# Moving three value units, one state load and one eviction in the mixing stretch of a fused decoder step

**Profiler page.** One profiled execution on the slowest core, in us unless ns is written; L12 is line 12 of the kernel. 1 busy time (PEld: TensorE's weight loads), 2 busy tenths in 40 slices (PEclk: granted clock), 3 DMA queues, 4 the chain that ended last, 5 costly groups with the idle time before them and its releaser, 6 DMA issues.

```text
span 1371.3 us, 31632 instructions
## 1 busy us (share of the span) xinstructions
PE 1352.8 (99%) x13342; PEld 1283.6 (94%) x13342; DVE 843.0 (61%) x946; ACT 686.7 (50%) x674; POOL 144.5 (11%) x270
## 2 busy tenths in 40 slices
PE   8999999999999999999999999999999999999999
PEld 8999999999777999999999999999887689999998
DVE  6666555567557766665566664555665587766643
ACT  6555446544327575554465553473342464665532
POOL 1000000343333000000000000003423300000000
PEclk9999999999999999999999999999999999999999
DMA  8556555788897555555555555558879945555553
GB/s 285 184 183 208 171 174 182 238 290 291 272 328 259 182 157 184 184 179 170 173 185 184 182 167 179 179 174 264 289 247 325 337 153 164 184 181 173 168 184 97
DMA packets 241292, 284.87 MB, mean 208 GB/s; under 512 B 8144, under 2 KB 223808, under 8 KB 241184
## 3 DMA queue, kind: packets, MB, share of 16 engines
q1 hardware_dynamic: 219600, 213.53, 48.6%
q0 software_dynamic: 21216, 69.49, 14.7%
q10 hardware_dynamic: 368, 0.31, 0.1%
HBM read 275.03 MB, written 8.26 MB: 207 GB/s over the span
## 4 chain that ended last, share of the span: by engine, by line
PE 89%; DVE 4%; DMA 3%; issue 2%; ACT 1%; POOLq 0%; POOL 0%; ACTq 0%; DVEq 0%
PE ps L818 26%; PE ps L820 26%; PE ps L819 26%; PE ps L992 2%; PE ps L1003 2%; PE ps L1087 2%; DMA kv<-in_cache_v 2%; PE ps L979 1%; DVE w_lo L1389 1%; ACT w_hi L538 1%; DMA kv<-in_cache_k 1%; DMA stage<-in_x_sample 1%; PE ps L1188 0%; POOLq L475 0%; PE ps L1155 0%
## 5 line engine op out<-in xcount | busy, mean ns | idle before, releaser
L818 PE MATMUL ps<-h_hi,w_hi 128*128 128x288 f32 x2112 | 617.7, 292 | 1.0 <-DVE h_lo L1416 0.7
L819 PE MATMUL ps<-h_hi,w_lo 128*128 128x288 f32 x2112 | 604.6, 286 | 0.0
L820 PE MATMUL ps<-h_lo,w_hi 128*128 128x288 f32 x2112 | 604.5, 286 | 0.0
L1389 DVE TENSOR_TENSOR w_lo<-raw,w_hi 128x2048 fp32r<-128x2048 f32 (+1 forms) x190 | 426.7, 2246 | 209.3 <-ACT w_hi L538 209.3
L538 ACT ACTIVATE w_hi<-raw 128x2048 fp32r<-128x2048 f32 (+1 forms) x190 | 355.9, 1873 | 343.6 <-PE ps L820 340.3
L818 PEld LDWEIGHTS ps<-h_hi,w_hi 128*128 128x128 f32 x2112 | 399.6, 189 | 22.4 <-issue 19.9
L819 PEld LDWEIGHTS ps<-h_hi,w_lo 128*128 128x128 f32 x2112 | 399.9, 189 | 0.6
L820 PEld LDWEIGHTS ps<-h_lo,w_hi 128*128 128x128 f32 x2112 | 399.7, 189 | 0.0
L818 PE MATMUL ps<-arena,w_hi 128*128 128x288 f32 x704 | 201.6, 286 | 0.0
L819 PE MATMUL ps<-arena,w_lo 128*128 128x288 f32 x704 | 201.4, 286 | 0.0
L820 PE MATMUL ps<-arena,w_hi 128*128 128x288 f32 x704 | 201.3, 286 | 0.0
(11 more groups left out here) (224 smaller groups left out, 1358.3 us busy)
## 6 DMA issues: line engine op xcount, KB each, us to landing
raw<-in_w_ffn SPq DMA_DIRECT2D x103, 1024.0 KB, 5.3
raw<-in_w_in SPq DMA_DIRECT2D x44, 1024.0 KB, 6.8
kv<-in_cache_k POOLq DMA_DIRECT2D x128, 256.0 KB, 4.5
kv<-in_cache_v POOLq DMA_DIRECT2D x128, 256.0 KB, 5.3
raw<-in_w_ffn SPq DMA_DIRECT2D x32, 896.0 KB, 5.1
raw<-in_w_o SPq DMA_DIRECT2D x8, 1024.0 KB, 5.2
raw<-in_w_pr SPq DMA_DIRECT2D x8, 512.0 KB, 3.9
raw<-in_w_pa SPq DMA_DIRECT2D x8, 512.0 KB, 4.9
```

The source lines that it names most:

```text
L818: pe.matmul(out, w, x, start=start, stop=False)
L819: pe.matmul(out, wl, x, start=False, stop=False)
L820: return pe.matmul(out, w, xl, start=False, stop=stop)
L1389: dve.tensor_tensor(w_lo[:, at, 0:n], raw[:, at, 0:n], w_hi[:, k % 2, 0:n].bitcast(F32), ALU.subtract)\
```

**Timings so far.**

| | before |
|---|---|
| median of three runs | 1373.63 us |
| the profiled execution | 1372.95 us |
| its span in the profile | 1371.3 us |
| TensorE busy (PE) | 1352.8 us, 99% |
| VectorE busy / ScalarE busy | 843.0 us, 61% / 686.7 us, 50% |
| granted TensorE clock in the windows of this stretch | 1.00 |
| DMA share, 345 to 365 us / 365 to 390 us / 390 to 410 us | 0.86 / 0.94 / 0.98 |
| same stretch in layer 1, 1045 to 1065 us / 1065 to 1090 us | 0.99 / 0.99 |
| slab 17 and state 1 issued (layer 0) | 349.49 us, 350.47 us |
| slab 18 and state 2 issued (layer 0) | 359.62 us, 360.03 us |
| state reads 1, 2, 3 on TensorE (layer 0) | 369.54 us, 382.11 us, 394.25 us |

**Reference program.**

```python
h = rmsnorm(x, g_mix); z = h @ w_in          # 1024 -> 5632 columns
qa, ka, va, qr, kr, vr, gr, gate_a, gate_r = split(z)
qa, ka = rmsnorm per head of qa, ka          # gains g_q, g_k
oa = block-sparse softmax attention          # prompt; sample rows over 8 cached pages of 128 each
o_r, s_new = retention(qr, kr * 128**-0.5, vr)   # sample rows: state (8, 4, 128, 128) read and rewritten
o_r = head_groupnorm(o_r) * silu(gr)
x = x + (sigmoid(gate_a) * (oa @ w_pa) + sigmoid(gate_r) * (o_r @ w_pr)) @ w_o
```

**Patch.** Value units 3 and 8 go behind the state read that followed them, and unit 10 behind the scores of the prompt's first four heads. The load of state 1 no longer waits for the transposed probabilities of the sample group, but for the use of slab 14, which is what slab 18 waits for; it stays ahead of slab 18 in the queue. On VectorE, the eviction of the second half of slab 3 (the last column of the keys) goes ahead of the query norm and the copies of the sample queries.

```diff
@@ SyncE's queue
                 load_state(0)
                 z_slab(17)
-                sp.wait_ge(sm_tr.sem, sm_tr.after(layer, 2))
+                sp.wait_ge(slab_used.sem, slab_used.after(layer, ZIN + 15))
                 load_state(1)
                 z_slab(18)
                 load_state(2)
@@ TensorE
                 quarter(14, 1, 1)
+                ret_state_read(0)
                 value_unit(3)
-                ret_state_read(0)
                 quarter(15, 0, 0)
...
                 quarter(17, 1, 0)
+                ret_state_read(3)
                 value_unit(8)
-                ret_state_read(3)
                 quarter(17, 1, 1)
...
                 quarter(18, 0, 1)
+                prompt_scores(0)
                 value_unit(10)
-                prompt_scores(0)
                 quarter(18, 1, 0)
@@ VectorE
                 z_half(3, 0)
+                z_half(3, 1)
                 qk_norm(0, G_Q)
                 dve.wait_ge(qk_done.sem, qk_done.after(layer, 1))
...
                 last.then_inc(q_blocks_done.sem, 1)
-                z_half(3, 1)
                 lo_slab(ZIN + 5)
```

**Estimate beforehand.** The prediction took TensorE, busy 99% of the span at full clock, to bound the kernel. Gains of 1.8 us at the key sums and 4.2 us from cached values sum to 6.0 us, giving 1367.6 us, range 1364.5 to 1371.5 us.

**Outcome.** The edit saved 0.56% of the run time.

| | before | after |
|---|---|---|
| median of seven runs each | 1372.6 us | 1365.42 us |
| ratio after / before | | 0.9944, 95% interval 0.9929 to 0.996 |
| span of the profiled execution | 1371.3 us | 1363.0 us |

The account below looks back on a forecast made before the run.

Parts of the forecast that it names:

- Only TensorE's idle time can be won: Whole kernel: TensorE is busy 99% of the span at full clock, so only its own idle time can be won.
- The early eviction, 1.8 us: Key sums: last key column ready about 1.7 us sooner, covering a 0.9 us TensorE stall in each layer; 1.8 us gained.
- The wait for cached values, 4.2 of 7.0 us: Value units 3, 8 and 10: later units and a later state 1 load win 4.2 us of 7.0 us in six waits.
- Part of the gain comes back at units 8 to 12: Units 8 to 12 or behind: part of the wait returns, with DMA share 0.94 to 0.99 and the bytes the same.
- State 1 too late, 1376.4 us: State 1 read: if landing took 12.2 us against about 8 us available, TensorE would stand 4.4 us per layer; about 1376.4 us.

Follow-up runs that it names:

- second comparison: The changed kernel, unaltered, run again on another chip against the kernel before: 1367.05 us, ratio 0.9941 (0.9924 to 0.9959).
- first batch: The 35 runs of the kernel before on the chip of the first four experiment kernels: median 1374.25 us.

**Why the prediction was right.**

The time was forecast at 1367.6 us, 6.0 us below 1373.63 us. It came out at 1365.42 us; the change gave 7.7 us, and 8.1 us in a second comparison. Direction and main mechanism, the removal of two kinds of idle time of TensorE, were right. Of the two terms one was too small and one too large, so the sum came out nearer than its parts; that much is luck.

**Only TensorE's idle time can be won, as it is busy 99% of the span at full clock: right of what the change did, not of the whole span.** What the edits shortened are stretches in which TensorE stood. But the mean granted clock before was 0.998: between 974.5 and 978 us it read 0.51. Among the key units of that layer the two traces differ by 2.1 us, and no edit touches them. PE's busy time fell too, from 1352.8 to 1348.8 us, in part because matmuls at half clock read as busy.

**The early eviction, 1.8 us: right in kind, too small.** It was counted as the visible stall of TensorE at the sums of the squared keys, 0.9 us in each layer. With the eviction moved alone, the kernel took 1370.71 us against 1374.25 us, ratio 0.9978, 3.0 us. The traces show two pieces, the same to 0.01 us in all four that have the eviction moved: the distance from the query sums to the key sums is 1.06 us shorter, and that from the key sums to the first scores another 0.49 us. The second piece was overlooked. Before, VectorE's copy of the first key unit ended 0.09 us ahead of the scores that need it. This copy stands behind the key norm, and the norm behind ScalarE's roots. ScalarE in turn makes the squares, rounds a slab, loads a table and only then starts the roots; in the trace before this work ended at 242.8 us and the key sums at 241.95 us, so it was the work of ScalarE and not the sums that held the roots. With the squares 2.4 us sooner (236.13 instead of 238.53 us; 1.7 us were expected for the eviction ahead of them), the roots started 2.3 us sooner (240.52 instead of 242.80 us) and the copy too (245.87 instead of 248.15 us); 0.3 us of each belong to the start of the execution. The scores then no longer waited. The row to look for was the 0.32 us of idle time ahead of the first scores, marked "issue", that is, without a named releaser. The term should have been 1.55 us per layer, 3.1 us in all.

**The wait for cached values, 4.2 of 7.0 us: somewhat too large, and credited in good part to the wrong edits.** The wait fell by 3.9 us in the first pair of traces, to 3.1 us. Over all traces the stretches it lies in (the one with unit 3 and the one with units 8 and 10) became shorter by 2.9 us. The prediction gave about 0.9 us each to the moves of units 3 and 8 behind a state read and 1.5 us to that of unit 10, and 1 to 2 us to state 1. But with the late load of state 1 alone the wait fell to 2.4 us, and with the three units moved alone only to 4.2 us. The stretch with unit 3 takes 8.71 us in the mean of the two kernels with neither units nor state load moved, 8.10 us with the units alone, 7.22 us in the mean of the two with the state load but not the units, and 7.59 us in the mean of the three with both. So the late load of state 1 is worth 1.49 us per layer by itself and 0.5 us where the units are moved already, and moving unit 3 gives 0.6 us by itself and nothing on top of the late load. The reason is contention: with the early load, the load of state 1 and the transfers of unit 3 were in flight together for 8.6 to 9.6 us, with the late one for 0 to 2.1 us, and unit 3 landed 0.9 us sooner in the mean (1.4 us in the kernels that leave the units in place). The load of state 1 now runs beside unit 5, which lands 1.0 us later, but still 2.9 us or more before its use in every trace with the late load. The Trainium skill says on its page "DMA: Bandwidth & Descriptors", section "Issuing engines are not separate DMA queues", that transfers started by different engines run on the same 16 DMA engines and interleave; the traces agree, as this load in SyncE's queue delayed unit 3 of GpSimd's queue by these 0.9 to 1.4 us.

**Part of the gain comes back at units 8 to 12: right, and it is nearly all that the moves of units 8 and 10 won.** The stretch of units 8 and 10 is 53.37 us in the mean of the eight layers with the units moved and 53.70 us in the eight without, 0.3 us apart where single values spread from 52.57 to 54.58 us. Unit 10 waited 1.0 us in the mean of the eight layers in which it was moved and 1.2 us in the others, although the scores ahead of it were to cover 1.5 us: its transfers took 9.3 us to land instead of 8.4 us. At unit 10 of layer 0 the changed kernel gave the transfer 9.8 us from the use of unit 8 (second half at 392.15 us, unit 10 due at 401.97 us), where it had 8.7 us before (393.80 to 402.53 us), but its second half was read 11.1 us after that use instead of 10.6 us. The DMA share between 360 and 385 us rose from 0.95 to 1.01 (a packet counts where it starts, so a share can pass 1). The bytes are the same in less time; that this traffic sets the landing is argued from these numbers, and no run took bytes away to show it.

**State 1 too late, 1376.4 us: did not happen.** State 1 is issued 8.1 us ahead of its read, landed 6.5 and 6.1 us after its issue, within the 5 to 7 us that were expected, and the read does not wait.

The main cause of the outcome: two moves that remove idle time of TensorE. The early eviction gives 3.1 us by the distances between the same instructions, and 3.0 us timed alone. The late load of state 1 gives 3.0 us at unit 3 by these distances where the units stay in place; timed alone it gave 1.1 us with an interval of -0.8 to 3.0 us, so its worth is shown by the traces and not by the times. Both together, without the units, were timed at 0.9952, 6.6 us. The three moved units gave 2.2 us timed alone (-0.1 to 4.5 us) and 0.6 to 1.5 us on top of the two; by the distances they add nothing to the late load (0.7 us lost at unit 3, 0.7 us won behind it). The runs don't settle whether they are worth anything. The distances add up to 6 us over all traces and to 7 us in the first pair, which the intervals of both comparisons hold.

The 8.3 us between the two profiled spans hold 1.3 us that are not the change's: 0.3 us at the start, and among the key units, where nothing was edited, 1.1 us lost in layer 0 and 2.1 us gained in layer 1; there the execution before had fallen to half clock for some matmuls, the one after had not. The rest is 3.1 us at the sums and scores, 2.8 us at unit 3 and 1.1 us behind it.

**What to carry to other kernels.**

When a stall is taken out of a chain, follow the chain to the next place where the bounding engine meets it: here the gain there was 0.49 us beside 1.06 us at the stall, and it stood in the profile only as a short "issue". When a transfer is late, first look for what else is in flight with it and can wait, before giving it more cover: here one edited wait did at unit 3 what the reordering was meant to do, by moving the load beside a unit that had 2.9 us or more to spare, while unit 10, given 1.5 us more cover, landed 0.9 us later. And compare landmarks over several traces: a stretch that nobody edited scattered by 5 us here, more than any part of the change was worth.

**What the runs showed of the hardware.**

A short wait can cost twice. In the second trace of the changed kernel, TensorE's clock fell to half behind a wait of 1.92 us for a key unit in layer 1. The timeline of TensorE, and the windows of it (us, busy time of PE, PEld, DVE, ACT and POOL, then granted clock, DMA share, GB/s):

```profile
970.35 1.07 PE L992 MATMUL ps<-const,kv 32*128 32x32 f32 x32 [1.92 <-DMA kv<-in_cache_k]
971.35 0.61 PE L818 MATMUL ps<-h_hi,w_hi 128*128 128x288 f32 x1
971.75 0.45 PE L819 MATMUL ps<-h_hi,w_lo 128*128 128x288 f32 x1
971.99 0.45 PE L820 MATMUL ps<-h_lo,w_hi 128*128 128x288 f32 x1
...
976.55 0.37 PE L818 MATMUL ps<-h_hi,w_hi 128*128 128x288 f32 x1
976.76 0.29 PE L819 MATMUL ps<-h_hi,w_lo 128*128 128x288 f32 x1
976.88 0.29 PE L820 MATMUL ps<-h_lo,w_hi 128*128 128x288 f32 x1
```

```profile
965.00:970.00 5.00, 3.40 (x79) 2.90 (x76) 1.01 (x3) 2.39 (x2) 2.15 (x4) 0.99 1.05 383
970.00:972.50 2.50, 2.15 (x37) 2.09 (x38) 0.96 (x1) 0.97 (x1) 1.49 (x3) 0.50 0.73 218
972.50:975.00 2.50, 2.50 (x12) 2.50 (x12) 2.46 (x2) 0.05 (x1) 1.90 (x4) 0.50 0.73 277
975.00:977.50 2.50, 2.50 (x27) 2.35 (x29) 0.29 (x1) 0.00 (x0) 0.00 (x0) 0.66 0.81 303
```

Matmuls of 288 columns start 0.24 us apart instead of 0.12 us, and PE reads as fully busy all the while; only the granted clock, 0.50, tells. That is the lower of its two levels, 1.2 of 2.4 GHz. Between 971.75 and 976.55 us that costs about 2.4 us, half of the 4.8 us, on top of the wait. The Trainium skill's page "TensorE: Matmul & The Clock Gate", section "Part 1: The HAM clock gate", names a half and a full clock as the two levels, and the 0.50 of these windows agrees with it.

Among the key units such drops stand in five of the eight traces, changed kernel or not: in layer 1 of the kernel before behind waits of 1.45 and 0.57 us, in the kernel with the state load alone in both layers, behind idle times of 1.63 and 1.55 us. The length of a single wait does not decide it: the kernel with units and state load waited 1.64 us at the same place of layer 1 and kept its full clock, and so did the kernel with all but the units behind 1.63 us in layer 0, though the clock of that one had fallen near 9.6 us of the execution, behind a wait of 1.81 us for the input of the samples. Of the kernel before, twelve executions at a mean granted clock of 1.000 took 1371.7 us in the mean, and six of the first batch at 0.996 took 1377.8 us. These 6 us hold the waits as well as the slow matmuls behind them, and are half of the 12 us over which the first batch of this kernel spreads, from 1369.5 to 1381.9 us. Why the key units land late in one execution and not in the next stays open.
